# Convolution chunks in pairs, and two gates ahead of the LayerNorm factor, in a gated decoder layer on eight cores

## The diff under test

TensorE issues the chunks of a group in two pairs, and what stood behind each of the two chunks behind the pair. ScalarE and VectorE take the same order: both chunks of the pair, then both tanh (ScalarE), or both GLU or query evictions with the gated products (VectorE). ScalarE also makes the next group's first gate (for the fourth group the first two) before the Ln table is loaded, not after the SiLU table has come back. No operation is added or left out.

```diff
@@ TensorE
-                for c in range(4):
-                    conv(tg, c)
-                    n = 4 * tg + c + 6
-                    if n < 16:
-                        glu(n // 4, n % 4)
-                    elif n == 16:
-                        gc_unit(nx, 0)
-                    elif n > 17:
-                        qc_unit(0, n - 18, side4())
+                for c0 in (0, 2):
+                    conv(tg, c0)
+                    conv(tg, c0 + 1)
+                    for n in (4 * tg + c0 + 6, 4 * tg + c0 + 7):
+                        if n < 16:
+                            glu(n // 4, n % 4)
+                        elif n == 16:
+                            gc_unit(nx, 0)
+                        elif n > 17:
+                            qc_unit(0, n - 18, side4())
@@ ScalarE
-                for c in range(4):
-                    n = 4 * tg + c + 6
-                    if n < 16:
-                        tanh(n // 4, n % 4)
-                    conv_out(tg, c)
+                for c0 in (0, 2):
+                    conv_out(tg, c0)
+                    conv_out(tg, c0 + 1)
+                    for n in (4 * tg + c0 + 6, 4 * tg + c0 + 7):
+                        if n < 16:
+                            tanh(n // 4, n % 4)
                 if nx < NTG:
+                    gc_gate(nx, 0)
+                    if tg == 2:
+                        gc_gate(nx, 1)
                     table(AF.Ln)
                     mean_square(tg)
                     ln_factor(tg)
                     table(AF.Silu)
                     for c in range(4):
-                        gc_gate(nx, c)
+                        if c > 1 or (c == 1 and tg < 2):
+                            gc_gate(nx, c)
                         swish(tg, c)
@@ VectorE
-                for c in range(4):
-                    conv_out(tg, c)
-                    n = 4 * tg + c + 6
-                    if n < 16:
-                        glu(n // 4, n % 4)
-                    elif n > 17:
-                        qc_out(0, n - 18)
-                    if tg == 2 and c == 3:
-                        ln_gated(1, 2)
-                    if tg > 0 and (tg, c) != (2, 2):
-                        ln_gated(tg - 1, c)
+                for c0 in (0, 2):
+                    conv_out(tg, c0)
+                    conv_out(tg, c0 + 1)
+                    for c in (c0, c0 + 1):
+                        n = 4 * tg + c + 6
+                        if n < 16:
+                            glu(n // 4, n % 4)
+                        elif n > 17:
+                            qc_out(0, n - 18)
+                        if tg > 0:
+                            ln_gated(tg - 1, c)
```

## The computation

```python
def conformer_conv(u, b_glu, w_dw, b_dw, ln_g, ln_b):
    u = u + b_glu
    a = u[..., :CONV_W] * jax.nn.sigmoid(u[..., CONV_W:])          # CONV_W = 512
    c = lax.conv_general_dilated(a, w_dw, ..., feature_group_count=CONV_W) + b_dw   # width 31, causal
    return jax.nn.silu(layernorm(c, ln_g, ln_b))

def reference(...):
    proj = rmsnorm(x, norm_g) @ w_in
    a = sliding_window_attention(q, k, v, positions, attn_sinks)   # window 128
    y_attn = (a * jax.nn.silu(g_attn)) @ w_o_attn
    c = conformer_conv(u_conv, b_glu, w_dw, b_dw, ln_g, ln_b)
    y_conv = (c * jax.nn.silu(g_conv)) @ w_pw + b_pw
    m = memory_cross_attention(q_cross, mem_n, w_mem_kv)
    y_cross = (m * jax.nn.silu(g_cross)) @ w_o_cross
    merged = gates[0] * y_attn + gates[1] * y_conv + gates[2] * y_cross
    return rmsnorm(x + merged @ w_out, final_norm_g)
```

## Where the time went without the edit

| | |
|---|---|
| time, median of 3 runs | 646.83 us (646.55 to 648.35) |
| span of the profiled execution, slowest of 8 cores | 645.9 us (643.4 to 645.9) |
| PE busy | 622.0 us, 96% |
| DVE busy | 329.2 us, 51% |
| ACT busy | 308.2 us, 48% |
| mean granted TensorE clock, per core | 0.996 to 0.999 of full speed |
| chain that ended last | PE 86%, ACT 5%, DMA 3%, issue 2% |

### One profiled run, no edit

The page is one execution under the profiler, slowest core; times in us unless marked ns, Lnnn a source line. Parts: engine busy times, 40 slices in busy tenths (PEclk is TensorE's granted clock), DMA queues, the critical chain, the costliest instruction groups (busy, mean ns, idle before and its releaser), DMA issues.

```text
span 645.9 us, 11402 instructions; the slowest of 8 cores (643.4 to 645.9 us)
## 1 busy us (share of the span) xinstructions
PE 622.0 (96%) x3719; PEld 290.3 (45%) x3719; DVE 329.2 (51%) x526; ACT 308.2 (48%) x534; POOL 104.4 (16%) x151
## 2 busy tenths in 40 slices
PE   7889999999999999999999999999999999999995
PEld 5434434444445545444444444444444444444442
DVE  6758676675244666554534333334444434444445
ACT  4697878663246667688673222221222221222224
POOL 7010001060002032100002111222122121212210
PEclk9999999999999999999999999999999999999999
DMA  8969606581663744397089902010040000411114
GB/s 244 321 203 142 219 1 101 96 130 42 151 137 87 159 120 96 68 160 141 1 128 154 109 1 81 19 65 33 35 163 33 0 33 34 162 66 66 59 40 162
DMA packets 23543, 65.63 MB, mean 102 GB/s; under 512 B 2624, under 2 KB 12096, under 8 KB 20544
## 3 DMA queue, kind: packets, MB, share of 16 engines
q0 software_dynamic: 8672, 26.74, 22.7%
q1 hardware_dynamic: 14672, 37.91, 20.6%
q10 hardware_dynamic: 144, 0.26, 0.1%
HBM read 71.07 MB, written 10.62 MB: 126 GB/s over the span
## 4 chain that ended last, share of the span: by engine, by line
PE 86%; ACT 5%; DMA 3%; issue 2%; DVE 1%; SPq 1%; ACTq 0%; DVEq 0%
PE psum L351 51%; PE psum L622 13%; PE psum L644 8%; ACT arena L784 4%; DMA arena<-win 3%; PE psum L557 2%; PE psum L461 1%; PE psum L468 1%; ACT L784 1%; PE psum L494 1%; DVE arena L1098 1%; PE psum L592 1%; PE psum L483 1%; PE psum L413 1%; PE psum L605 1%
## 5 line engine op out<-in xcount | busy, mean ns | idle before, releaser
L351 PE MATMUL psum<-arena 128*128 128x512 bf16 x1664 | 383.1, 379 | 4.3 <-ACT arena L784 3.5
L351 PEld LDWEIGHTS psum<-arena 128*128 128x128 bf16 x1664 | 159.9, 98 | 202.6 <-issue 16.2
L784 ACT ACTIVATE arena<-psum 128x512 bf16<-128x512 f32 (+1 forms) x260 | 144.7, 589 | 184.9 <-PE psum L351 166.9
L784 ACT ACTIVATE arena<-arena 128x512 f32<-128x512 f32 (+4 forms) x206 | 124.9, 630 | 121.6 <-DVE arena L1098 90.5
L1098 DVE TENSOR_TENSOR arena<-psum,arena 128x512 f32<-128x512 f32 (+3 forms) x143 | 103.8, 738 | 152.3 <-PE psum L622 57.7
L1098 DVE TENSOR_TENSOR arena<-arena 128x512 bf16<-128x512 f32 (+3 forms) x119 | 78.8, 672 | 51.3 <-ACT arena L784 41.2
L622 PE MATMUL psum<-arena 128*128 128x512 bf16 x384 | 98.5, 379 | 0.0
L1537 POOL TENSOR_TENSOR arena<-arena 128x512 f32<-128x512 f32 (+4 forms) x66 | 59.6, 908 | 135.9 <-DVE arena L1106 132.0
L1106 DVE SCALAR_TENSOR_TENSOR arena<-psum,arena 128x512 f32<-128x512 f32 (+2 forms) x52 | 37.0, 712 | 51.8 <-PE psum L622 43.8
L622 PEld LDWEIGHTS psum<-arena 128*128 128x128 bf16 x384 | 37.6, 98 | 45.3
L644 PE MATMUL psum<-arena 128*128 128x512 bf16 x256 | 57.4, 379 | 0.0
(11 more groups left out here) (73 smaller groups left out, 233.8 us busy)
## 6 DMA issues: line engine op xcount, KB each, us to landing
arena<-win POOLq DMA_DIRECT2D x11, 1024.0 KB, 16.5
arena<-taps SPq DMA_DIRECT2D x32, 271.8 KB, 5.4
arena<-xtok SPq DMA_DIRECT2D x16, 512.0 KB, 5.7
arena<-xm SPq DMA_DIRECT2D x15, 512.0 KB, 15.2
out<-arena POOLq DMA_DIRECT2D x12, 512.0 KB, 3.0
arena<-win SPq DMA_DIRECT2D x8, 512.0 KB, 17.4
arena<-wo POOLq DMA_DIRECT2D x3, 1024.0 KB, 22.1
taps<-arena SPq DMA_DIRECT2D x16, 136.0 KB, 3.3
```

The costliest lines, as they stand in the source:

```text
L351: ins = e.matmul(bank(b), lhsT=w[:, c, kc, :], rhs=src[:, kc, :], start=kc == 0, stop=kc == KC - 1)
L784: return e.activation(out=out, in_=in_, func=func, **kw)
```

## Timing with the edit

Slower: a run takes 1.3% more time than it did.

The changed kernel takes 655.33 us (median of 4 runs, 654.12 to 656.45), beside 647.59 us for the kernel before on the same chip. Some executions take 4 to 18% longer, whichever the kernel, with a lower granted clock on the cores of a die; the ratios, the losses worked out from them and the two times of the pairs alone leave these out. The ratio is 1.0126 (1.0104 to 1.0148), or 8.2 us slower.

What follows compares the result with a forecast made beforehand. TensorE was taken to bound the kernel, busy 622.0 of 645.9 us. Gains of 1.2 and 1.20 us, together 2.4, were to be given back by a bank wait of some 2.5: sum +0.1 us, 646.9 us, between 645.2 and 648.4.

Steps and rivals of the forecast that it cites:

- no change the likeliest case: Whole kernel: time within 0.3% of the kernel before, chance 0.62; faster 0.21, slower 0.17.
- The step that failed: Convolution stage, groups before the fourth: more projections between chunks, so TensorE should show no wait there.
- the step that was seen, and sized too small: Third and fourth groups: two copies before the first tanh delay GLU and mean square; TensorE waits some 2.5 us.
- The 5.4 us of VectorE's work: Third group, first GLU to second eviction's end: all now precedes the last two evictions, which end near 242.9.
- Eight dropped switches: TensorE, convolution stage: eight of sixteen switches between chunks and projections go, about 0.15 us each, gaining 1.2 us.
- The wait of 1.20 us for a gate's bank: TensorE, ahead of a cross query unit: the wait for ScalarE should go, as that gate is made earlier.
- the strongest case for a gain: Fourth group's first eviction: VectorE clears the bank earlier than reckoned, 2.4 us stay, 644.4 us; faster had 0.21.

## Afterwards

### Why the prediction was wrong

The forecast was 646.9 us, between 645.2 and 648.4, with no change the likeliest case; the kernel takes 655.33 us.

**The main cause is a small copy that stands behind a big load.** Issuing the chunks in pairs finishes the first pair of the third group earlier, and that is what a load of 1.1 MB into the tap buffer (the convolution's input for the next group) waits for: it starts at 229.58 us and not at 233.51. The relayout of the second group's first swish, two copies of 64 KB within SBUF, is issued at 230.06 and not at 228.02. So the load now goes first, and the two copies land 6.2 and 8.1 us behind their issue and not 2.1. The third swish needs the buffer that they read, and the gate behind that swish frees the PSUM bank of a projection unit: TensorE waits 5.91 us, and then runs eight matmuls in 3.53 us and not 1.89, at a granted clock of 0.50. With that load, and the same load one group earlier, held until the relayouts had landed, and nothing else changed, the loss fell from 8.2 to 2.5 us.

The Trainium skill's page "DMA: Bandwidth & Descriptors", in its section "Issuing engines are not separate DMA queues", says that transfers started by different engines end up on the same 16 DMA engines and interleave. The trace agrees: this load is SyncE's and this relayout GpSimd's, and the relayout's 7.2 us (median) beside 2.1 are the price.

**The step that failed.** The prediction followed ScalarE, VectorE and TensorE and named no DMA, as if all of them landed as before. It said that the first three groups, which have more projections between chunks, would show no wait. The third group has the longest one, on every core: ScalarE's wait for the relayout there is 5.5 to 7.5 us. That an earlier end on TensorE releases a transfer, and what this meets, was not asked. Nor was the gate priced that moves ahead of the second group's LayerNorm factor: it waits 3.54 us for VectorE's last gated product of the first group, which reads the buffer that this gate writes and which the pairs put behind both GLUs.

**Both parts are needed for it.** The pairs bring the load forward; the gate with its wait of 3.54 us holds the relayout back. Times below count from the third group's first convolution matmul:

| | relayout leaves | load leaves | kernel |
|---|---|---|---|
| kernel before | 0.26 us | 5.75 us | 647.59 us |
| pairs alone | 0.25 us | 2.07 us | 648.29 and 649.01 us |
| gates alone | 0.57 us | 5.75 us | 646.79 us, ratio 0.9987 (0.9977 to 0.9998) |
| both | 2.56 us | 2.08 us | 655.33 us, ratio 1.0126 |

Only with both does the load leave first. A change of two parts, each worth about a microsecond either way, cost eight together.

**What remains is the step that was seen, and sized too small.** The prediction said that two copies ahead of the tanh delay VectorE's GLU in the third group, and so the mean square (forecast near 246.7 us) and the fourth group's first eviction, and that TensorE then waits 2.5 us for a bank. With the load held, the mean square came at 247.30 us and the wait was 3.36 us, and the pair of chunks behind it took 3.44 us and not 1.93: the granted clock, 0.60 from 256 to 260 us, added 1.5 us that the forecast did not count, and a wait of 0.66 us for the last copy stood before the statistics. The 5.4 us of VectorE's work counted from the first GLU hold the last two evictions and do not all precede them, as the prediction has it; the end that it gives, 242.9, is that of the evictions (242.64 with the load held). With the old order of tanh and copies as well, the mean square came at 244.33, the wait was 2.07, the pair took 1.93 and the kernel 645.42 us, a ratio of 0.9973 (0.9961 to 0.9984).

**What was right.** Eight dropped switches between convolution and projections were forecast at 1.2 us; the balance of the stage gives 1.4, and with the load held and the old order of tanh and copies, where the stage is 1.1 us shorter (88.64 against 89.75) with 0.7 us more of waits, 1.8. The wait of 1.20 us for a gate's bank went, as forecast. And the strongest case for a gain was priced at 2.4 us (644.4): with both obstacles away (the early load, and the copies ahead of the tanh) the kernel gained 1.7 (645.42), with 2.07 us of the wait for the bank still there.

**What stays open.** In the kernel with the held load two loads wait, the third group's and the fourth group's; which of the two gives how much of the 5.7 us was not tried apart. The waits of 0.48 and 0.51 us in the second group were gone with it, too. The pairs alone have two times and no interval, so their loss of about a microsecond is not settled. That the gate's wait makes the relayout late rests on the traces; a gate with a buffer of its own was not tried.

### What to carry to other kernels

When a change lets an engine finish earlier, list the transfers that wait for that end, and look in the trace at what else is on the DMA queues in those microseconds: a load that is in no hurry can step in front of a copy that is. Ask of every operation that moves ahead what its buffer waits for. A hold on the load, with a semaphore that is already there, is a cheap test and may be the cure. Price a wait of the busiest engine with the clock that it may lose behind it, and try the parts of a change apart as well as together.

### What the runs showed of the hardware

- The small copies did not pass the load. The first of them, issued 0.5 us behind it, took 6.2 and 8.1 us, and ScalarE went on at 238.91 us, when the DMA share had fallen from 0.94 to 0.04. Their data came late, and not their signal alone: from 231 to 237 us the load's queue moved 176 packets and the queue of the copies 41 of its 128; 69 more followed from 237 to 238. The Trainium skill's page "DMA: Bandwidth & Descriptors", in its section "Queues, rings and completion order", says that a DMA engine takes turns between queues packet by packet; by that a copy of 64 KB, some 32 packets here, should have come through well before the end of the load's 176. Here it did not, and the measurement decides; why is open.
- Behind the wait of 5.91 us TensorE's granted clock was 0.50, the lower of its two levels, and eight matmuls took 3.53 us; behind the wait of 2.07 us, with the load held and the old order of tanh and copies, a pair of chunks took the usual 1.93 us.
